# Moving the sample's fourth q row, value taps and state updates in the last projection groups of a hybrid decoder layer

**Profile.** How to read it: one execution, slowest core, us unless ns; L and a number is a source line. 1 busy time by engine, 2 the same in 40 slices (tenths; PEclk the granted TensorE clock), 3 DMA queues, 4 the chain that set the end, 5 groups by cost and what they waited for, 6 DMA issues and landing times.

```text
span 1182.9 us, 21785 instructions; the slowest of 8 cores (1160.4 to 1182.9 us)
## 1 busy us (share of the span) xinstructions
PE 1034.2 (87%) x6729; PEld 524.9 (44%) x6836; DVE 559.6 (47%) x1172; ACT 368.6 (31%) x592; POOL 457.8 (39%) x615
## 2 busy tenths in 40 slices
PE   3787999995559998998576989999999999999996
PEld 1354555542325554555434434444444444444443
DVE  0142344363446898898776040553507171531027
ACT  1212322221114676677634312122230213121210
POOL 3053553324004776776523714233060605142420
PEclk9998999999679999999585999999999999999999
DMA  9959659975325667865897999559172915355401
GB/s 140 178 106 162 111 107 200 174 177 120 81 73 135 145 150 135 200 157 141 228 206 156 155 151 209 83 132 158 32 134 84 181 31 90 54 117 97 72 1 72
DMA packets 99727, 151.90 MB, mean 128 GB/s; under 512 B 27520, under 2 KB 55436, under 8 KB 99616
## 3 DMA queue, kind: packets, MB, share of 16 engines
q0 software_dynamic: 32000, 74.02, 40.0%
q1 hardware_dynamic: 65304, 68.07, 22.1%
q10 hardware_dynamic: 2312, 8.41, 1.8%
HBM read 185.11 MB, written 35.15 MB: 186 GB/s over the span
## 4 chain that ended last, share of the span: by engine, by line
PE 70%; DMA 12%; DVE 7%; issue 6%; POOL 2%; ACT 2%; DVEq 0%; SPq 0%; ACTq 0%; POOLq 0%
PE pp L2108 18%; PE pp L2080 16%; PE pp L724 16%; PE pp L698 5%; PE pp L1353 4%; DMA arenaX<-w_in 4%; PE pp L1569 2%; DMA arenaY<-YR 2%; DMA arenaY<-xgrp 2%; DMA arenaY<-SQ 2%; ACT arenaX L1679 1%; PE pp L2095 1%; DVE arenaX L1751 1%; DMA arenaY<-w_up 1%; PE pp L796 1%
## 5 line engine op out<-in xcount | busy, mean ns | idle before, releaser
L2285 POOL TENSOR_TENSOR arenaX<-arenaY 128x512 bf16<-128x512 f32 x128 | 133.8, 1048 | 280.7 <-ACT arenaY L2156 280.2
L724 PE MATMUL pp<-arenaX,arenaY 128*128 128x512 bf16 (+2 forms) x973 | 219.5, 373 | 16.4 <-DMA arenaX<-w_in 5.0
L724 PEld LDWEIGHTS pp<-arenaX,arenaY 128*128 128x128 bf16 x1024 | 95.3, 99 | 117.6 <-issue 27.1
L1679 ACT ACTIVATE arenaX<-pp,negm 128x1024 bf16<-128x1024 f32 x96 | 106.3, 1113 | 94.7 <-PE pp L1569 91.9
L2156 ACT ACTIVATE arenaY<-pp 128x512 f32<-128x512 f32 x128 | 76.1, 597 | 184.8 <-PE pp L2080 167.3
L1137 POOL TENSOR_TENSOR arenaY<-arenaY 128x256 bf16<-128x256 f32 (+4 forms) x76 | 50.0, 658 | 200.9 <-DVE arenaY L954 199.7
L698 PE MATMUL pp<-arenaY,arenaX 128*128 128x512 bf16 x384 | 96.3, 403 | 26.8 <-DMA arenaX<-w_in 15.9
L2080 PE MATMUL pp<-arenaX,arenaY 128*128 128x512 bf16 x498 | 114.9, 379 | 1.8 <-DMA arenaY<-w_up 1.0
L2080 PE MATMUL pp<-arenaY 128*128 128x512 bf16 x502 | 113.6, 386 | 1.6 <-ACT arenaY L2156 0.9
L2108 PE MATMUL pp<-arenaX 128*128 128x512 bf16 x504 | 112.0, 379 | 0.4
L2108 PE MATMUL pp<-arenaZ,arenaX 128*128 128x512 bf16 x499 | 110.8, 379 | 0.9 <-issue 0.3
(11 more groups left out here) (227 smaller groups left out, 1430.8 us busy)
## 6 DMA issues: line engine op xcount, KB each, us to landing
arenaY<-w_up POOLq DMA_DIRECT2D x64, 512.0 KB, 6.3
arenaX<-VV SPq DMA_DIRECT2D x69, 130.0 KB, 3.9
arenaY<-xgrp POOLq DMA_DIRECT2D x7, 1024.0 KB, 15.9
arenaX<-w_in POOLq DMA_DIRECT2D x6, 1024.0 KB, 21.6
arenaX<-xpair POOLq DMA_DIRECT2D x9, 512.0 KB, 13.4
VV<-arenaY SPq DMA_DIRECT2D x32, 130.0 KB, 6.8
OB<-arenaX SPq DMA_DIRECT2D x16, 260.0 KB, 2.3
arenaY<-OB SPq DMA_DIRECT2D x64, 65.0 KB, 3.0
```

Source lines behind the costliest of these rows:

```text
L724: ins = e.matmul(out[:, c0:512], lhsT=x_t[:, c, :], rhs=w_t, start=c == 0, stop=c == 7)
L1679: e.activation(out=Pexp[b % 2][:, half * 1024:(half + 1) * 1024], in_=pp[score_pair(2 * b + half)], func=AF.Exp, bias=negm[:, 0:1], scale= ...
L2285: e.tensor_tensor(out=hT[:, k % 16, :], in0=relu_t[hk % 2], in1=relu_t[hk % 2], op=ALU.mult).then_inc(s_hT, 1)
```

**Starting point.**

| | before |
|---|---|
| median of 3 runs | 1193.77 us (1191.87 to 1196.52) |
| profiled execution | 1184.46 us |
| its span, slowest core (core 0) | 1182.9 us |
| spans of cores 0 to 7 | 1182.9, 1163.2, 1181.2, 1170.9, 1160.4, 1181.9, 1182.8, 1182.8 us |
| TensorE matmul busy | 1034.2 us (87%) |
| VectorE busy | 559.6 us (47%) |
| ScalarE busy | 368.6 us (31%) |
| GpSimd busy | 457.8 us (39%) |
| DMA moved | 151.90 MB, mean 128 GB/s |

**Computes.**

```python
def dilated_branch_sample(q, k_all, v_all, window, dil, rel_bias):
    taps = jnp.arange(window // dil + 1)
    idx = W + jnp.arange(T)[:, None] - taps[None, :] * dil
    kg = k_all.astype(F32)[:, idx]          # 128 cached rows for each branch, and the row itself
    vg = v_all.astype(F32)[:, idx]
    logits = jnp.einsum('bthd,btjhd->bthj', q, kg) * HD_ATT ** -0.5 + bias[None, None]
    p, lse = softmax_stats(logits)
    o = jnp.einsum('bthj,btjhd->bthd', p, vg)
...
def retention_chunk(q, k, v, state):        # C == 1 for the sample
    o_inner = jnp.einsum('bhqk,bkhv->bqhv', scores, v)
    o_cross = jnp.einsum('bqhd,bhdv->bqhv', q, state) * decay
    new_state = jnp.exp(lg * C)[None, :, None, None] * state + jnp.einsum('bkhd,bkhv->bhdv', k_dec, v)
```

**Patch.** The fourth q row is loaded in group 6 instead of group 7, ahead of the states. The value taps are loaded in two lots of six, in the last two quarters of group 7, and the first of them waits for the states to have landed. The outer products and state updates of the four samples move ahead, so that the last outer product lies in the last quarter of group 7, and the last state update, the gate and the last norm follow in that order. `state_new` waits for the cross product as well, since it overwrites the states that the cross product reads.

```diff
-        (6, 3): logits(6, 8) + s_unit["qr"] + s_unit["kr"] + s_unit["vr"] + sample("k_scaled"),
-        (7, 0): sample("state_in", "q_row3") + logits(8, 10) + sample("qT", ("v_masked", 0), ("v_masked", 1)),
-        (7, 1): sample("taps_v", "qTm") + logits(10, 12) + sample("hmask_in", "cross", ("skv", 0)),
-        (7, 2): sample(("state_new", 0), ("skv", 1), "logits_own", "own_x", "ret_out"),
-        (7, 3): sample("logits_T", ("state_new", 1), ("v_masked", 2), ("skv", 2), "softmax"),
+        (6, 3): sample("q_row3") + logits(6, 8) + s_unit["qr"] + s_unit["kr"] + s_unit["vr"] + sample("k_scaled"),
+        (7, 0): sample("state_in") + logits(8, 10) + sample("qT", ("v_masked", 0), ("v_masked", 1), ("skv", 0)),
+        (7, 1): sample("qTm") + logits(10, 12) + sample("hmask_in", "cross", ("state_new", 0), ("skv", 1), ("v_masked", 2)),
+        (7, 2): sample("logits_T", ("state_new", 1), ("skv", 2), "logits_own", ("taps_v", 0), "own_x", "ret_out", ("v_masked", 3)),
+        (7, 3): sample(("state_new", 2), ("skv", 3), "softmax", ("taps_v", 1)),
     }
@@
-    first += s_unit["gate"] + [("norm", ("qT", 7))] + sample(("bound", 0), ("bound", 1), ("bound", 2))
-    first += sample(("state_new", 2), ("v_masked", 3), ("bound", 3), ("skv", 3), ("state_new", 3))
+    first += sample(("state_new", 3)) + s_unit["gate"] + [("norm", ("qT", 7))]
+    first += sample(("bound", 0), ("bound", 1), ("bound", 2), ("bound", 3))
@@
         elif step == "state_new":
+            e.wait_ge(s_scr, 1)
             e.wait_ge(s_skv, k + 1)
@@
             elif step == "taps_v":
                 e.wait_ge(s_lg, 9)
-                load_taps(range(12), tap_v, 512, s_tapv)
+                e.wait_ge(s_st, 16)
+                load_taps(range(6 * k, 6 * k + 6), tap_v, 512, s_tapv)
```

**Forecast.** The prediction took the last projection group as bound by the fourth q row's transfer, not TensorE. Gains of 17.5 + 2.5 + 5.5 = 25.5 us on core 0 gave 1169 us, range 1160 to 1182 us.

**Outcome.** The kernel now needs 1.3% less time.

| | before | changed |
|---|---|---|
| median | 1194.03 us (1191.87 to 1196.52, 4 runs) | 1179.34 us (1177.99 to 1185.49, 4 runs) |
| ratio | | 0.987, 95% interval 0.9831 to 0.9909 |
| profiled execution, span of the slowest core | 1182.9 us (core 0) | 1178.5 us (core 1) |
| span of core 0 | 1182.9 us | 1161.4 us |
| spans of the 8 cores | 1160.4 to 1182.9 us | 1161.4 to 1178.5 us |

The changed kernel was timed once more beside one of the experiments: 1174.71 us against 1193.45 us, ratio 0.9817 (0.974 to 0.9894). So the gain is 14.7 us in one comparison and 18.7 in the other, by medians. Medians are over all executions, the ratios and their intervals over the fast ones alone, and the profiled execution of the kernel with the row alone moved was one of the slow ones, so only its stretches up to the start of attention are used.

The account below looks back on a forecast made before the run.

Parts of the forecast that it names:

- The wait for the row: Last projection group, logit 9: fourth q row lands 19.36 us after its request; VectorE stands 21.7 us, TensorE 20.9 us.
- The cross product behind the states: Last projection group: cross product waits for the states alone, starting near 289 us instead of 306.57, 17.5 us less.
- The clock: Cross product: part of its 6.02 us at a lowered clock goes, 2.5 us less by estimate.
- The tail: End of the stage: state store goes at about 340 us instead of 345.80, landing at 345.3, 5.5 us less.
- the stages behind the barrier only shift: Later stages, from attention on: they start behind a barrier and should only shift; no gain or loss counted.
- The way to slower: Last two quarters: 3 MB of taps hold up k, v and state stores and attention's first loads, 31 us; slower 0.03.

**Why the prediction was right in its direction and too large in its sum.**

The forecast was 25.5 us less on core 0 and a time of 1169 us, with a range of 1160 to 1182; measured were 1179.34 us, in a second comparison 1174.71.

**The main cause.** The measured gain (1194.03 to 1179.34 us; 1193.45 to 1174.71 in a second comparison) comes from two steps together: the fourth q row is asked for earlier, ahead of the 1 MB of states, and the twelve value taps, 3 MB, are kept out of the way of those states. With these two edits alone, the row asked for in group 6 and the taps held until the states had landed, and all else as before, the kernel took 1173.47 us against 1193.45, ratio 0.983. With the row alone moved it took 1192.84 against 1196.65, ratio 0.9955 (0.9903 to 1.0008); with everything but the row's move 1184.69, ratio 0.9948 (0.9896 to 1.0001). Neither is clear of no change. The hold of the taps alone was not run. Before, the cross product started 20.6 us after the states were asked for, on the mean of the cores; with the two edits 7.8 us, which is when the states are there.

The Trainium skill says, in "DMA: Bandwidth & Descriptors", under "Issuing engines are not separate DMA queues", that transfers started by different engines run on the same 16 DMA engines and interleave. The traces agree: in the kernel before, the taps, asked for by GpSimd from 280.58 us on core 0, and the states, asked for by SyncE at 280.77, were in flight together, and the states took 19.4 us; held apart they took 6.5 in the changed kernel and 7.9 with the two edits alone. GpSimd's request in the timeline of the kernel before, core 0:

```profile
280.58 6.45 POOL L1169 DMA_DIRECT2D arenaW<-cache  x12
```

**The wait for the row, gone: right; what it uncovers: right only because of the other edit.** The fourth q row feeds logit 9, and VectorE stood at that logit until it landed. The prediction took VectorE's wait of 21.7 us for the row as the bound and named the states as the next. The row moved alone gave nothing, since the states beside the taps landed 18.6 us after their request and held the cross product for as long. The prediction counted on the taps being held back, which made its step come out; it did not say that without the hold the row's move is worth little or nothing.

**The cross product behind the states, 17.5 us forecast: the step that failed.** The prediction had it start when the states are there, by estimate 8 us after their request. They were there after 6.5 us on core 0, but the cross product started at 294.97 and not 289, 11.6 us earlier than before. The change puts the first outer product into TensorE's order ahead of the projections of the next quarter. It needs the masked v, which VectorE reaches only behind logits 8 and 9; TensorE waited 3.0 us for it, spent 2.03 us on the outer product, and then had 8.5 us of projections and norm sums (284.93 to 293.42) to do before the cross product, the first eight of them slowly (3.52 us against 1.83 for the next eight; granted clock 0.66 from 280 to 290 us). Another 1.6 us went by until VectorE, late by the same projections, had the masked q. With the two edits alone, the outer product in its old place, those projections were done at 287.5 us, before the states landed at 291.5, and the cross product started 0.2 us after the states. From the request for the states to the cross product it is 13.3 and 12.9 us in two traces of the changed kernel against 7.8, on the mean of the cores, so the early outer product costs 5 us there. It was not undone by itself; that it is the cause is read from these traces. TensorE in the timeline of the kernel with the two edits alone, core 0:

```profile
285.56 1.89 PE L724 MATMUL pp<-arenaX,arenaY 128*128 128x512 bf16 x8
291.69 1.51 PE L757 MATMUL pp<-arenaY,samp_small 128*4 128x128 f32 x11 [4.24 <-DMA arenaY<-state]
```

**The clock, 2.5 us: right.** The cross product took 3.67 us instead of 6.02. Before, TensorE had stood 20.9 us and the granted clock was 0.50 to 0.55, the lower level of 1.2 GHz; after the change it did projections up to the cross product, and the clock was 1.00, or 2.4 GHz, in that window. With the two edits alone, where TensorE still stood idle for 4.2 us before it, the cross product took 5.32 us (clock 0.83 from 290 to 300 us).

**The tail, 5.5 us: right in its mechanism, a little large.** The prediction had the store of the new states leave earlier, since it no longer waits for the last outer product and update, and so free the barrier ahead of attention. The stretch from the last norm's reduction to the first scores of attention took 13.06 us before (338.15 to 351.21) and 8.30 after (324.78 to 333.08), 4.8 us less than before. (The forecast's own end points, 351.0 and 345.3 us, lie 5.7 us apart.) The state store no longer waits for an outer product and left at 326.64 us. It is no longer last, though: GpSimd's last step of the first stage, at 327.61, goes with a drain of 5.36 us, GpSimd's wait ahead of the barrier, which ended at 332.95, while SyncE was through at 332.0. Moving the outer products ahead for this gained 4.3 to 4.8 us (42.5 to 37.7 and 38.2 from the cross product to attention) and cost the 5 us above, so the new order gives nothing net: 51.0 us in all against 50.3 for the two edits alone.

**From core 0 to the slowest core.** On core 0 the first stage ended 18.1 us earlier (351.2 to 333.1) and the whole 21.5 us earlier (1182.9 to 1161.4), against 25.5 forecast. But core 0 no longer sets the time. Before, the states took 15.2 to 19.4 us on four cores and 8.9 to 9.7 on the others, and cores began attention between 328.1 and 352.0 us; the slow four had the most to gain, and the mean start moved only 11.1 us (340.6 to 329.5). (In a second profiled execution of the changed kernel it was 324.7, so 15.8 us earlier; when a core asks for the states differs by some us between launches.) What follows differs between cores. Core 1 began attention at 328.0 us, 7.5 earlier than before, and ended at 1178.5, 15.3 later. From TensorE's longest waits on core 1 of the changed kernel, 560 to 800 us (w_up are the first weights of the MLP):

```profile
PE pp L2082 <- DMA arenaY<-w_up: 13.1, 6, 3.9
...
PE pp L1589 <- DMA arenaX<-VV: 4.6, 1, 4.6
```

The same core before waited 1.7 us for w_up there:

```profile
PE pp L2080 <- DMA arenaY<-w_up: 1.7, 2, 1.5
```

That is 11.4 of the 22.8 us by which this core's time from attention to the end grew; the rest was not taken apart. Such waits are not new: in the kernel before, core 7 had 23.6 us of them from 560 us on and ended at 1182.8.

The prediction held that the stages behind the barrier only shift, and took one core for the slowest. On the mean of the cores the first stage, counted from the request for the states, became 14.4 us shorter (65.4 to 51.0), and the time from attention to the end grew by 2.6 us in one trace of the changed kernel and 1.5 in the other. So most of the shortfall stands in the first stage: the early outer product, and cores whose states were never as late as those of core 0. With only half the bytes of each w_up load brought, in both kernels, the time from attention to the end is 817 to 827 us on every core, and the kernels lie 20.5 us apart instead of 14.7 or 18.7, but 3 us of that stand in the first stage of the two halved ones. That the slowest core gives something back in the MLP is likely, a few us at most, and is not shown.

**The way to slower.** The prediction feared that the taps, in two lots over the last two quarters, hold up the stores and the first loads of attention. They did not, and they did not even go there: nothing held GpSimd back once the states had landed, so it asked for both lots within 7 us, in the quarter of the cross product. GpSimd's requests on core 0 of the changed kernel:

```profile
288.69 3.27 POOL L1170 DMA_DIRECT2D arenaW<-cache  x6 [7.59 <-DMA arenaY<-state]
...
292.41 3.26 POOL L1170 DMA_DIRECT2D arenaW<-cache  x6
```

The DMA share fell from 1.05 (290 to 300 us) to 0.67 and 0.18 in the next two windows of 10 us, so the taps were in before the state store, which started 0.36 us behind the store of the retention output. Attention started on every core between 323.2 and 333.6 us.

**What to carry to other kernels.**

When a late transfer holds an engine, look at all transfers that were in flight beside it and at who waits for each: of two waits side by side, the removal of one can leave the other in full, and the cheapest edit is often to hold back the bulk load that nobody needs yet (here one more wait, for taps that were used some 50 us later). A small step that is moved ahead in the order of TensorE must have its inputs by then, or it makes everything behind it late. And a gain read on the slowest core of several is worth that much only until another core sets the time: read the same stretch on all cores, and the spread of what follows.

**What the runs showed that was not expected.**

- GpSimd's drain ahead of the barrier takes 5.35 us in each trace in which it was read (5347 ns before, 5349 and 5356 ns in the two traces of the changed kernel, core 0), against 7 ns for SyncE's and 189 to 814 for VectorE's. It was hidden behind the state store and now ends last, by about 1 us. The instructions that start it, in the changed kernel's trace of core 0:

```profile
L535 POOLq DRAIN  x1: 5349/5349/5349, 327.6 to 327.6; - x1
...
L535 SPq DRAIN  x1: 7/7/7, 332.0 to 332.0; - x1
```

- With the taps in flight beside them, the states landed in two groups of times on cores of one launch: 8.9, 9.2, 9.5 and 9.7 us on four, 15.2, 17.2, 17.4 and 19.4 us on the others. The cores that asked by 274.4 us were in the first group, those that asked from 276.3 us on in the second. These times count from each core's own start. In the launch with the row alone moved the order did not hold: a core that asked at 272.8 us waited 21.0 us, one that asked at 275.1 only 9.4. Whether the other cores' taps are what slows some of them was not tried.
- With the w_up loads halved (half the bytes of each, from the fifth load on) the kernel before took 1179.35 us against 1196.65 (ratio 0.9919), and its mean time from attention to the end fell from 835.2 to 822.2 us, 13.0 us a core. TensorE's recorded waits for w_up before sum to only 37.4 us over eight cores, 4.7 a core, so by these two traces the streaming of these weights costs more than the waits that carry its name. By which way was not tried.
